# MLP up product with the weights stationary and all 256 tokens moving, and the norm's squared factor applied at the last addition

## What was changed

For blocks 1 to 7 the up product takes a 128 x 128 tile of weights as the stationary operand and moves all 256 tokens, so that its result comes out with hidden features in the partitions and tokens in the free dimension, two tiles of features in each of the two PSUM banks. The result needs no transposes: after ReLU and square, ScalarE and VectorE split it from SBUF straight into `ys`. The norm's factor belongs to a token, which is no longer a partition there; since relu(r a)^2 = r^2 relu(a)^2 for r > 0, ReLU is taken without it and r^2 multiplies the down product's sum at the last addition. Block 0 keeps its old form of product and its transposes, without the factor. The down product is the same in shape and number.

```diff
@@ TensorE
+    def cols_turned(self, blk, src, k0, g, xin, ready):
+        x = self.k.x[xin]
+        if k0 == 0:
+            self.pair = [self.hold(blk, p) for p in range(2)]
+        for i in range(g):
+            u, hi, lo = self.next_unit(src(k0 + i))
+            for j in range(2):
+                kt = 2 * (k0 + i) + j
+                for t in range(2):
+                    self.wait_ge(*self.at(*ready(t, kt)))
+                self.wait_ge(*self.at("lo", u))
+                for f in range(4):
+                    o, c = self.pair[f // 2][:, f % 2 * T:(f % 2 + 1) * T], slice(f * P, (f + 1) * P)
+                    self.do.matmul(o, hi[:, j, c], x[:, 0, kt, :], start=(kt == 0 and f % 2 == 0), stop=False)
+                    self.do.matmul(o, hi[:, j, c], x[:, 1, kt, :], start=False, stop=False)
+                    m = self.do.matmul(o, lo[:, j, c], x[:, 0, kt, :], start=False, stop=(kt == 7 and f % 2 == 1))
+                    keys = [("w", u)] if (j, f) == (1, 3) else []
+                    if kt == 7 and f % 2:
+                        keys.append((blk, f // 2))
+                    if keys:
+                        m.then_inc(*self.up("mm", *keys))
...
@@ ScalarE
-            self.wait_ge(*self.at("rs", "mlp", t))
-            self.do.activation(self.s2(f"m{b}")[:, t, :], self.ps(blk, t), ACT.Relu,
-                               scale=self.small(f"r_mlp{t}", 1)).then_inc(*self.up("am", (blk, t)))
+            self.do.activation(self.s2(f"m{b}")[:, t, :], self.ps(blk, t), ACT.Relu).then_inc(*self.up("am", (blk, t)))
+
+    def mlp_split(self, b, p):
+        self.wait_ge(*self.at("pm", ("up", b), p))
+        if b >= 2:
+            self.wait_ge(*self.at("mm", ("dn", b - 2), 1))
+        k = 4 * (b % 2) + 2 * p
+        v = self.s2(f"m{b}")[:, p, :].rearrange("p (f n) -> p f n", f=2)
+        self.do.copy(self.k.x["ys"][:, 0, k:k + 2, :], v).then_inc(*self.up("xh", ("mt", b, p)))
@@ VectorE
+    def mlp_split(self, b, p):
+        k = 4 * (b % 2) + 2 * p
+        x = self.k.x["ys"][:, :, k:k + 2, :]
+        v = self.s2(f"m{b}")[:, p, :].rearrange("p (f n) -> p f n", f=2)
+        self.wait_ge(*self.at("xh", "mt", b, p))
+        self.do.tensor_tensor(x[:, 1], v, x[:, 0].bitcast(F32), ALU.subtract).then_inc(*self.up("xl", ("mt", b, p)))
+
+    def mlp_factors(self):
+
+        for t in range(2):
+            f = self.small(f"r_mlp{t}", 1)
+            self.wait_ge(*self.at("rs", "mlp", t))
+            self.do.tensor_tensor(self.small(f"r2{t}", 1), f, f, ALU.mult).then_inc(*self.up("dm", ("r2", t)))
+
     def finish_x(self, t, j, *done):
         v = self.k.X[:, t, j * 512:(j + 1) * 512]
+        self.wait_ge(*self.at("dm", "r2", t))
         self.wait_ge(*self.at("mm", *done))
-        self.do.tensor_tensor(v, self.ps("mlp_out", t, j), v, ALU.add).then_inc(*self.up("rx", ("x", "end", t, j)))
+        self.do.scalar_tensor_tensor(v, self.ps("mlp_out", t, j), self.small(f"r2{t}", 1), v, ALU.mult,
+                                     ALU.add).then_inc(*self.up("rx", ("x", "end", t, j)))
@@ order of the work
     def turn_m(b, t):
-        E.mlp_turn(b, t)
+        if b:
+            E.mlp_split(b, t)
+        else:
+            E.mlp_turn(b, t)
...
-            E.cols(("up", b), at_col(W["mlp_w1"], 512 * b), k0, g, "xs", turned("mlp"), "am", None if b or k0 else "mlp")
+            if b:
+                E.cols_turned(("up", b), at_col(W["mlp_w1"], 512 * b), k0, g, "xs", turned("mlp"))
+            else:
+                E.cols(("up", b), at_col(W["mlp_w1"], 512 * b), k0, g, "xs", turned("mlp"), "am", None if k0 else "mlp")
...
+            if b == 1 and k0 == 1:
+                E.mlp_factors()
```

More of the change, by code:

```diff
@@ L330, in cols @@
             self.after(pre)
+    def cols_turned(self, blk, src, k0, g, xin, ready):
+        self.u += g
     def rows(self, acc, w, kts, n0, nk, xin, off, ready, first, last, done, pre=None):
@@ L456, in cols, with cols_turned @@
             self.after(pre)
+    def cols_turned(self, blk, src, k0, g, xin, ready):
+        x = self.k.x[xin]
[18 more added lines that the diff above has]
+                        m.then_inc(*self.up("mm", *keys))
+        if k0 + g == 4:
+            for p in range(2):
+                self.let((blk, p), "am", blk, p)
     def rows_open(self, w, kts):
@@ L2192 @@
 mem_keys mem_keys_turn ma_norm ma_turn ma_scores softmax ma_sums eight ma_eight ma_out out_norm
-ret_turn ret_scores ret_out ret_scale ret_gates ffn_turn mlp_turn
+ret_turn ret_scores ret_out ret_scale ret_gates ffn_turn mlp_turn mlp_split mlp_factors
 diff_lambda diff_norm diff_turn diff_scores diff_combine diff_wturn diff_out
@@ L2938, in turn_m @@
     def turn_m(b, t):
-        E.mlp_turn(b, t)
+        if b:
+            E.mlp_split(b, t)
+        else:
+            E.mlp_turn(b, t)
         if t == 1:
-            E.give(f"m{b}", ("mx", "mt", b, 1))
+            E.give(f"m{b}", ("xl", "mt", b, 1) if b else ("mx", "mt", b, 1))
     def down_m(b):
@@ L2945, in down_m @@
             E.rows("mlp_out", W["mlp_w2"], range(4 * b + i, 4 * b + i + 1), i, 4, "ys", 4 * (b % 2),
-                   lambda t, kt: ("xl", "mt", b, t), b == 0, False, ("dn", b))
+                   lambda t, kt: ("xl", "mt", b, kt % 4 // 2 if b else t), b == 0, False, ("dn", b))
             E.ahead()
@@ L2970, in last @@
     def last(t, js):
-        E.rows_half("mlp_out", t, 0, 3, 1, 4, "ys", 4, lambda t, kt: ("xl", "mt", 7, t), False, js)
+        E.rows_half("mlp_out", t, 0, 3, 1, 4, "ys", 4, lambda t, kt: ("xl", "mt", 7, kt % 4 // 2), False, js)
     last(0, (0, 1))
```

## What the kernel has to compute

```python
def rmsnorm(x, g):
    xf = x.astype(jnp.float32)
    y = xf * lax.rsqrt(jnp.mean(xf * xf, axis=-1, keepdims=True) + NORM_EPS)
    return (y * g.astype(jnp.float32)).astype(x.dtype)
...
        h = rmsnorm(x, norm_mlp_g[i])
        x = x + jnp.square(jax.nn.relu(h @ mlp_w1[i].astype(dt))) @ mlp_w2[i].astype(dt)
    return rmsnorm(x, norm_final_g)
```

## Where the time went without the edit

| | before |
|---|---|
| median of 3 runs | 1263.24 us (1263.05 to 1263.55) |
| profiled execution, its own time | 1263.99 us |
| span of its trace | 1262.7 us |
| TensorE matmul (PE) busy | 1248.0 us, 99% of the span, 7002 matmuls |
| TensorE weight loads (PEld) busy | 1031.9 us, 82% |
| VectorE busy | 797.8 us, 63% |
| ScalarE busy | 688.2 us, 55% |
| GpSimd busy | 126.0 us, 10% |
| granted TensorE clock | 0.998 of full speed |
| PE's share of the chain that ended last | 95% |

### Its profile

How to read it: one execution, slowest core, us unless ns; L and a number is a source line. 1 busy time by engine, 2 the same in 40 slices (tenths; PEclk the granted TensorE clock), 3 DMA queues, 4 the chain that set the end, 5 groups by cost and what they waited for, 6 DMA issues and landing times.

```text
span 1262.7 us, 17264 instructions
## 1 busy us (share of the span) xinstructions
PE 1248.0 (99%) x7002; PEld 1031.9 (82%) x7002; DVE 797.8 (63%) x1084; ACT 688.2 (55%) x1019; POOL 126.0 (10%) x113
## 2 busy tenths in 40 slices
PE   8999999999999999999999999999999999999997
PEld 6888888888888888888888887888888888888886
DVE  5657755566788566566566987736766755654553
ACT  6666544443778644444447756546754364644443
POOL 1130000000221210000000312000320000201001
PEclk9999999999999999999999999999999999999999
DMA  8755476855454657665546545333456543555561
GB/s 285 227 164 177 145 230 200 264 188 168 146 166 150 219 157 246 200 189 182 183 129 200 151 134 149 104 104 99 145 202 229 175 150 117 198 187 183 183 198 52
DMA packets 119216, 220.17 MB, mean 174 GB/s; under 512 B 8304, under 2 KB 54128, under 8 KB 119136
## 3 DMA queue, kind: packets, MB, share of 16 engines
q1 hardware_dynamic: 115312, 206.08, 51.2%
q0 software_dynamic: 2672, 10.20, 2.5%
q10 hardware_dynamic: 1152, 2.78, 0.6%
HBM read 215.88 MB, written 3.15 MB: 173 GB/s over the span
## 4 chain that ended last, share of the span: by engine, by line
PE 95%; DVE 1%; DMA 1%; ACT 1%; issue 0%; POOL 0%; SPq 0%; ACTq 0%; DVEq 0%
PE ps L392 27%; PE ps L394 27%; PE ps L393 27%; PE ps L409 1%; PE ps L763 1%; PE ps L621 1%; PE ps L740 1%; PE ps L1018 1%; PE ps L751 1%; PE ps L1030 1%; PE ps L1003 1%; PE ps L723 0%; DMA raw<-in_w_gate_up 0%; PE ps L421 0%; PE ps L712 0%; PE ps L551 0%
## 5 line engine op out<-in xcount | busy, mean ns | idle before, releaser
L1520 DVE TENSOR_TENSOR spl<-raw,spl 128x1024 fp32r<-128x1024 f32 x387 | 470.6, 1239 | 151.7 <-ACT spl L1051 150.6
L1051 ACT CAST spl<-raw 128x1024 fp32r<-128x1024 f32 x387 | 400.0, 1050 | 185.0 <-PE ps L394 92.8
L392 PE MATMUL ps<-spl,xs 128*128 128x512 f32 x1056 | 421.7, 399 | 0.0
L394 PE MATMUL ps<-spl,xs 128*128 128x512 f32 x1056 | 412.0, 390 | 0.0
L393 PE MATMUL ps<-spl,xs 128*128 128x512 f32 x1056 | 411.2, 389 | 0.0
L394 PEld LDWEIGHTS ps<-spl,xs 128*128 128x128 f32 x1056 | 198.2, 188 | 42.5
L392 PEld LDWEIGHTS ps<-spl,xs 128*128 128x128 f32 x1056 | 198.4, 188 | 40.6 <-issue 1.5
L393 PEld LDWEIGHTS ps<-spl,xs 128*128 128x128 f32 x1056 | 198.6, 188 | 39.0 <-issue 0.5
L392 PE MATMUL ps<-spl,ys 128*128 128x512 f32 x496 | 200.7, 405 | 0.1
L394 PE MATMUL ps<-spl,ys 128*128 128x512 f32 x496 | 194.5, 392 | 0.0
L393 PE MATMUL ps<-spl,ys 128*128 128x512 f32 x496 | 193.9, 391 | 0.0
(11 more groups left out here) (313 smaller groups left out, 1018.2 us busy)
## 6 DMA issues: line engine op xcount, KB each, us to landing
raw<-in_w_in SPq DMA_DIRECT2D x112, 512.0 KB, 3.9
raw<-in_w_gate_up SPq DMA_DIRECT2D x176, 256.0 KB, 4.1
raw<-in_mlp_w SPq DMA_DIRECT2D x64, 512.0 KB, 4.3
raw<-in_w_down SPq DMA_DIRECT2D x44, 512.0 KB, 4.4
raw<-in_w_out SPq DMA_DIRECT2D x24, 512.0 KB, 3.8
raw<-in_xattn_wk SPq DMA_DIRECT2D x8, 512.0 KB, 3.9
raw<-in_xattn_wv SPq DMA_DIRECT2D x8, 512.0 KB, 4.4
raw<-in_w_branch_gdn SPq DMA_DIRECT2D x8, 512.0 KB, 3.3
```

The lines of the kernel that those rows point to most:

```text
L392: self.do.matmul(bank, xh, hi, start=start, stop=False)
L394: m = self.do.matmul(bank, xl, hi, start=False, stop=stop)
L1051: self.do.copy(self.k.spl[:, u % NH, 0, :], self.k.raw[:, u % NR, :]).then_inc(*self.up("hi", (u,)))
L1520: self.do.tensor_tensor(lo, self.k.raw[:, u % NR, :], hi.bitcast(F32), ALU.subtract).then_inc(*self.up("lo", (u,)))
```

## Forecast, written ahead of the run

The prediction took TensorE's gapless matmul stream to bound the kernel where the change acts. Transposes -6.2 us, new matmuls -0.3 us and the end +0.1 us sum to -6.4 us: 1256.8 us, range 1255.3 to 1260.5 us.

## Measured

The kernel needs nearly the same time, 0.21% less.

| | before | after |
|---|---|---|
| median of 15 runs each | 1263.55 us | 1260.82 us |
| ratio after to before, 95% interval | | 0.9979 (0.9973 to 0.9986) |
| span of the trace | 1262.7 us | 1259.5 us |
| PE busy, matmuls | 1248.0 us, 7002 | 1244.9 us, 7282 |
| granted TensorE clock | 0.998 | 0.999 |

The change makes the kernel faster by 0.21%, 2.7 us (1.8 to 3.4 us by the interval). That is the direction of the prediction and less than half of its 6.4 us.

What follows compares the result with a forecast made beforehand.

Steps and rivals of the forecast that it cites:

- TensorE bounds the stage, so only its own stream counts: Where the change acts, matmuls follow one another without a gap, so only what TensorE's own stream costs counts.
- A group of four transposes costs 0.44 us of TensorE's stream, fourteen of them 6.2 us, all on the path: Blocks 1 to 7: removing two transpose groups per block, about 0.44 us each, saves 6.2 us, all on the path.
- 96 matmuls of 256 columns cost 0.112 to 0.114 us each, no more than the 48 of 512: Up product: 10.75 to 10.95 us a block against 10.9 us; -0.9 to +0.5 us over seven blocks, taken as -0.3 us.
- The end gets longer by at most 0.1 us: End of the kernel: the addition with a factor adds at most 0.1 us.
- Weight loads that hold TensorE for their full 188 ns: Up product, strongest rival: loads do not overlap, 18.0 us a block, 50 us more, about 1307 us; slower had 0.06.
- The milder rival: Up product: a matmul distance of 0.120 us adds 4.5 us, giving 1261.5 us, no change; within 0.2% had 0.10.
- The 0.84 on a gain of over 0.2%: Whole kernel: chance given to faster by over 0.2%, beside 0.10 for within 0.2% and 0.06 for slower.

## Afterwards

### Why the direction was right and the size wrong

The main cause of the measured outcome: the seven blocks shed fourteen groups of transposes, worth 6.5 us, and pay 4.5 us of it back because one matmul of 512 moving columns became two of 256, and each of these fp32r matmuls costs about 13 ns beside its columns. With the old up product and the transposes left out, the kernel took 1256.99 us against 1264.14 us before (6.7 us less by the ratio of the runs, 4.9 to 8.6). With the new up product and the transposes kept, it took 1268.28 us (4.0 us more by the ratio, 2.5 to 5.7). Both together give 2.7 us less, 1263.55 to 1260.82 us, with an interval of 1.8 to 3.4 us. By the traces 6.5 - 4.5 = 2.0 us, which is also what the changed stage lost (170.45 to 168.44 us); the interval holds it, and no run shows where the other 0.7 us would come from.

- **TensorE bounds the stage, so only its own stream counts: right.** PE is busy for 99% of the span before and after. In the changed blocks TensorE was busy for 168.00 of 168.00 us at a granted clock of 1.00. ScalarE and VectorE took the splits from SBUF (0.61 and 0.69 us each) with no wait of TensorE for them, and without the transposes a turn of up and down product took 21.76 us, which is 96 matmuls at 0.2267 us and nothing else.
- **A group of four transposes costs 0.44 us of TensorE's stream, fourteen of them 6.2 us, all on the path: right, slightly small.** A turn went from 22.69 to 21.76 us with the transposes left out, so a group cost 0.465 us and fourteen 6.5 us.
- **96 matmuls of 256 columns cost 0.112 to 0.114 us each, no more than the 48 of 512: this step failed.** They cost 0.1200 us each, 11.52 us a block against 10.88 us, so +0.64 us a block and +4.5 us in all where the sum had -0.3 us. The forecast borrowed the price from two neighbours that differ in a second thing. One was a narrow fp32r product with 32 stationary columns, at 0.114 us. With the stationary tile of the new product cut to 32 columns its matmuls still took 0.1178 us, so the width is worth 2.2 ns and does not explain the narrow product's price. The other was plain fp32 with 128 moving columns, at 0.112 us. That price holds no separate cost to carry over: plain fp32 with 256 columns took 0.216 us in the same kernel, so its columns cost about twice what they cost in fp32r, and 0.112 us is almost all column time. It showed that weight loads can follow one another every 0.112 us, but not what the fp32r matmuls cost.
- **The right price could be read from the old up product itself.** The granted clock was 1.00 in this stage, the 2.4 GHz level, so 512 columns are 512 / 2.4 = 213.3 ns, and the matmuls stood 226.7 ns apart: 13.3 ns beside the columns. Half the columns and the same 13.3 ns are 106.7 + 13.3 = 120.0 ns, which is what the changed kernel shows to the nanosecond (11.52 us for 96).
- **A stated figure against this one.** The Trainium skill ("TensorE: Matmul & The Clock Gate", section "Wait — 56ns, not 53.3ns?") states that a warm matmul costs its columns at 2.4 GHz and about 2.5 ns more, whatever the number of columns. The trace agrees that the addition is the same at 256 and at 512 columns; its size in this stream of fp32r matmuls, each with a weight load of its own, is 13.3 ns, and the measurement decides. By the page's 2.5 ns the split would cost 48 x 2.5 = 0.12 us a block, an estimate five times too small.
- **The end gets longer by at most 0.1 us: nearly.** The addition with the factor takes 746 ns against 686 ns, two of them in a row on the last half; from the last matmul's start to the end the trace has 6.9 us against 6.8 us.
- **The rivals.** Weight loads that hold TensorE for their full 188 ns, with the end at 1307 us, did not appear: records of 192 ns stood 120 ns apart. The milder rival, a distance of 0.120 us with the end at 1261.5 us, was the truth, and it was put outside the range of 1255.3 to 1260.5 us although no row excluded it. A range ought to reach over the one term that no row prices directly. The 0.84 on a gain of over 0.2% is not borne out either: the measured 0.21%, with an interval of 0.14 to 0.27%, lies on that line, and the direction came out because the transposes' 6.5 us were enough to cover a term that was missed.

What the runs leave open: what the 13.3 ns consist of. Alternating PSUM banks and weights left the distance at 0.120 us, and a quarter of the stationary width took 2.2 ns off. Why the narrow product runs at 0.114 us was not tried. About 1.35 us of the difference between the two spans lies ahead of the changed stage; that point fell anywhere from 1084.1 to 1085.5 us in the four traces of kernels with the new up product, whose work ahead of it is equal, so no trace shows it to be an effect of the change.

### What to carry to other kernels

Before a matmul is cut in two, take from its own stream what it costs beside its columns (the distance from start to start less the columns at the granted clock) and charge that once for every matmul more: here 13.3 ns x 336 = 4.5 us against 6.5 us of transposes saved. Swapping the stationary and the moving operand to be rid of transposes pays only by the difference. By the same account it would pay in full only where the moving side still fills 512 columns, which no run here tried. When a shape has no row in the trace, scale the nearest row of the same type and width instead of borrowing a shorter one of another type (here plain fp32, whose columns cost about twice as much), and let the range reach to the worse of the two.

### What was not expected of the hardware

- The part of an fp32r matmul's distance that does not go with its columns was the same, 13.3 ns, at 512 columns (226.7 ns) and at 256 (120.0 ns), with 128 stationary columns.
- Weight loads recorded at 192 ns each ran at one every 120 ns, and the matmuls' 13.3 ns beside their columns were no more than with one load every 227 ns; loads of 32 columns, recorded at 108 ns, brought the distance down by 2.2 ns only.
- Four transposes among fp32r matmuls took 0.465 us of the stream, although the next matmul's start stood only 0.35 us behind the first transpose's: the matmul behind them took longer to hand over (0.32 us to the next start in place of 0.227 us, with a record of 0.47 us in place of 0.39 us).
- Plain fp32 matmuls with full stationary tiles stood 0.112 us apart at 128 moving columns and 0.216 us at 256, about twice the column time of fp32r and only 3 to 5 ns beside it.
